# Regrouping the plain and rounded products of a feed-forward in rows

**Trace summary.** The page is one execution under the profiler, slowest core; times in us unless marked ns, Lnnn a source line. Parts: engine busy times, 40 slices in busy tenths (PEclk is TensorE's granted clock), DMA queues, the critical chain, the costliest instruction groups (busy, mean ns, idle before and its releaser), DMA issues.

```text
span 1539.8 us, 29016 instructions; the slowest of 8 cores (1523.7 to 1539.8 us)
## 1 busy us (share of the span) xinstructions
PE 1361.1 (88%) x12371; PEld 979.7 (64%) x12371; DVE 883.8 (57%) x1118; ACT 673.1 (44%) x1080; POOL 682.7 (44%) x393
## 2 busy tenths in 40 slices
PE   5999999998888888999999999999997787377777
PEld 5887877887777787777777777777753432122222
DVE  5541677676555576876766666777654413433334
ACT  5434656555443366555555555565652221200000
POOL 2457644421456655755565656565620001333320
PEclk9999999998999999999999999999998787699999
DMA  8676644333000268999999998878789999499997
GB/s 242 201 206 195 179 136 138 124 110 110 16 17 17 80 217 248 273 283 260 264 254 272 254 256 271 267 251 263 258 278 338 332 331 347 148 334 340 333 342 273
DMA packets 121743, 348.55 MB, mean 226 GB/s; under 512 B 7648, under 2 KB 11888, under 8 KB 113296
## 3 DMA queue, kind: packets, MB, share of 16 engines
q1 hardware_dynamic: 106512, 272.23, 57.3%
q0 software_dynamic: 11936, 72.11, 14.5%
q10 hardware_dynamic: 3168, 2.36, 0.6%
HBM read 345.62 MB, written 1.05 MB: 225 GB/s over the span
## 4 chain that ended last, share of the span: by engine, by line
PE 57%; DMA 21%; DVE 13%; ACT 4%; issue 3%; POOL 2%; SPq 0%; ACTq 0%; DVEq 0%; POOLq 0%
PE ps L1191 25%; DMA arena<-v,raw 10%; PE ps L1177 8%; PE ps L838 4%; PE ps L851 4%; PE ps L1102 3%; DMA arena<-w_in 3%; DVE wl L1898 2%; PE ps L906 2%; PE ps L853 2%; POOL wl L726 2%; DMA arena<-w_out 1%; DMA under_u<-w_wq 1%; PE ps L1453 1%; DMA under_w<-w_wq 1%
## 5 line engine op out<-in xcount | busy, mean ns | idle before, releaser
L726 POOL TENSOR_TENSOR wl<-raw,wh 128x1024 fp32r<-128x1024 f32 x121 | 293.0, 2426 | 299.2 <-ACT wh L1482 298.3
L1482 ACT ACTIVATE wh<-raw 128x1024 fp32r<-128x1024 f32 x222 | 227.3, 1054 | 206.9 <-PE ps L1191 72.6
L1898 DVE TENSOR_TENSOR wl<-raw,wh 128x1024 fp32r<-128x1024 f32 x101 | 196.6, 1947 | 78.3 <-ACT wh L1482 78.3
L851 PE MATMUL ps<-uhl,wh 128*128 128x320 f32 (+2 forms) x544 | 162.5, 373 | 25.1 <-DVE uhl L1878 17.4
L1191 PE MATMUL ps<-wh,uhl 128*128 128x512 f32 x472 | 153.5, 406 | 0.7 <-issue 0.7
L2501 DVE SCALAR_TENSOR_TENSOR arena<-arena,ps 128x2048 f32<-128x2048 f32 x32 | 73.2, 2288 | 129.0 <-DMA arena<-v,raw 129.0
L853 PE MATMUL ps<-uhl,wl 128*128 128x160 f32 (+2 forms) x544 | 137.1, 252 | 0.0
L851 PEld LDWEIGHTS ps<-uhl,wh 128*128 128x128 f32 x544 | 106.3, 195 | 33.8 <-issue 20.6
L1453 PE MATMUL ps<-arena,xT 128*32 128x512 f32 x256 | 118.8, 607 | 0.8 <-ACT xT L1842 0.8
L838 PE MATMUL ps<-uhl,wh 128*128 128x256 f32 x544 | 110.3, 304 | 0.2 <-DVE wl L1898 0.2
L853 PEld LDWEIGHTS ps<-uhl,wl 128*128 128x128 f32 x544 | 107.7, 198 | 0.3 <-issue 0.2
(11 more groups left out here) (426 smaller groups left out, 2868.3 us busy)
## 6 DMA issues: line engine op xcount, KB each, us to landing
raw<-w_gu SPq DMA_DIRECT2D x30, 1024.0 KB, 8.3
under_u<-w_gu SPq DMA_DIRECT2D x30, 1024.0 KB, 8.2
arena<-w_gu SPq DMA_DIRECT2D x28, 1024.0 KB, 8.4
raw<-w_z SPq DMA_DIRECT2D x54, 512.0 KB, 4.4
raw<-w_qkv SPq DMA_DIRECT2D x48, 512.0 KB, 4.9
raw<-w_out SPq DMA_DIRECT2D x32, 512.0 KB, 4.6
arena<-w_down SPq DMA_DIRECT2D x16, 1024.0 KB, 6.1
raw<-w_down SPq DMA_DIRECT2D x14, 1024.0 KB, 5.6
```

What stands on the lines that cost most here:

```text
L726: pool.tensor_tensor(w_lo(g), raw_of(g), w_hi(g).bitcast(F32), ALU.subtract).then_inc(lo_by["pool"], 1)
L851: pe.matmul(bank(b)[:, at:at + 2 * n].rearrange("p (n t) -> p n t", n=2), w_hi(g)[:, tile_c], pair[:, :, k0 + c, cols], start=first and c ...
L1482: act.activation(w_hi(g), raw_of(g), ACT.Copy).then_inc(hi_ready, 1)
L1898: dve.tensor_tensor(w_lo(g), raw_of(g), w_hi(g).bitcast(F32), ALU.subtract).then_inc(lo_by["dve"], 1)
```

**Old kernel.**

- time, median of three runs: 1555.07 us (1538.24 to 1557.7)
- the profiled execution's own time: 1541.74 us
- its span on the slowest core: 1539.8 us
- TensorE matmuls, busy: 1361.1 us (88%)
- VectorE, busy: 883.8 us (57%)
- ScalarE, busy: 673.1 us (44%)
- GpSimd, busy: 682.7 us (44%)
- rounded products of the feed-forward (line 1191) in the chain that ended last: 25%
- plain products of the feed-forward (line 1177) in that chain: 8%

**Reference program.**

```python
u = rms_norm(h, norm2_g[l])
gate, up = jnp.split(u @ w_gate_up[l], 2, axis=-1)
h = h + (jax.nn.silu(gate) * up) @ w_down[l]
```

**Change tried.** In a gate or up block the four steps' plain products all come first and their rounded products after them. In the very first block, whose normalised rows are still being made, it is the other way round. The product of the pair before is turned back between the two. In a down block the steps go in groups of three, three, two and three: the plain products of a group, then its rounded ones; the turn lies between the plain and the rounded products of the second group.

```diff
+GU_STEPS = ((0, 1, 2, 3),)
+DOWN_STEPS = ((0, 1, 2), (3, 4, 5), (6, 7), (8, 9, 10))
...
+            def gate_up(n, half, s, rounded):
+
+                k0, g, fresh = 4 * s, G0 + PAIR_U * n + UKT * half + 2 * s, n == half == 0
+                if rounded:
+                    rounded_rows(2 * half, g, lambda k: UN[:, 0, k0 + k, :], lambda k: UN[:, 1, k0 + k, :],
+                                 s == 0, s == 3, each=DT + k0 if fresh else None)
+                    return
+                arrived(g)
+                if fresh:
+                    pe.wait_ge(res_ready, DT)
+                plain_rows(2 * half + 1, g, lambda k: U_LAST[:, k0 + k, :], s == 0, s == 3)
+
...
-                    for s in range(4):
-                        k0 = 4 * s
-                        g = G0 + PAIR_U * n + UKT * half + 2 * s
+                    for steps in GU_STEPS:
                         fresh = n == half == 0
-                        if not fresh:
-                            arrived(g)
-                            plain_rows(2 * half + 1, g, lambda k: U_LAST[:, k0 + k, :], s == 0, s == 3)
-                        rounded_rows(2 * half, g, lambda k: UN[:, 0, k0 + k, :], lambda k: UN[:, 1, k0 + k, :],
-                                     s == 0, s == 3, each=DT + k0 if fresh else None)
-                        if fresh:
-                            if s == 0:
-                                pe.wait_ge(res_ready, DT)
-                            plain_rows(1, g, lambda k: U_LAST[:, k0 + k, :], s == 0, s == 3)
-                        if n and s == 2 and half == 0:
+                        for s in () if fresh else steps:
+                            gate_up(n, half, s, False)
+                        if n and half == 0 and steps[-1] == 3:
                             turn_product(n - 1)
+                        for s in steps:
+                            gate_up(n, half, s, True)
+                        for s in steps if fresh else ():
+                            gate_up(n, half, s, False)
...
-                for s in range(PAIRS):
-                    if b == 0:
-                        pe.wait_ge(gu_ev, s + 1)
-                        pe.wait_ge(gh_ready, 2 * s + 2)
-                    k0 = 4 * s
-                    arrived(D0 + BLOCK_U * b + 2 * s)
-                    plain_rows(2 * (b % 2) + 1, D0 + BLOCK_U * b + 2 * s, lambda k: G_LAST[:, k0 + k, :], s == 0,
-                               s == PAIRS - 1)
-                    rounded_rows(2 * (b % 2), D0 + BLOCK_U * b + 2 * s, lambda k: gh[:, k0 + k, :],
-                                 lambda k: gl[:, k0 + k, :], s == 0, s == PAIRS - 1)
-                    if s == 2 and b == 0:
-                        turn_product(PAIRS - 1)
-                    elif s == 2:
-                        turn_down(b - 1)
+                for steps in DOWN_STEPS:
+                    for s in steps:
+                        if b == 0:
+                            pe.wait_ge(gh_ready, 2 * s + 2)
+                        arrived(D0 + BLOCK_U * b + 2 * s)
+                        plain_rows(2 * (b % 2) + 1, D0 + BLOCK_U * b + 2 * s,
+                                   lambda k: G_LAST[:, 4 * s + k, :], s == 0, s == PAIRS - 1)
+                    if steps == DOWN_STEPS[1]:
+                        if b == 0:
+                            turn_product(PAIRS - 1)
+                        else:
+                            turn_down(b - 1)
+                    for s in steps:
+                        if b == 0:
+                            pe.wait_ge(gu_ev, s + 1)
+                        rounded_rows(2 * (b % 2), D0 + BLOCK_U * b + 2 * s, lambda k: gh[:, 4 * s + k, :],
+                                     lambda k: gl[:, 4 * s + k, :], s == 0, s == PAIRS - 1)
```

**Forecast.** It took TensorE, busy 100.00 of 100 us at full clock, to set the time, with DMA keeping up. Saved trips of 38 us less 23 us of waits gave 15 us, hence 1531 us, range 1512 to 1548.

**Effect.** Slower: a run takes 1.5% more time than it did.

| | before | after |
|---|---|---|
| median | 1553.86 us (1538.24 to 1557.7, 4 runs) | 1571.24 us (1569.96 to 1572.57, 4 runs) |
| ratio after / before, 95% interval | | 1.0154 (1.0108 to 1.0200) |
| span of the profiled execution, slowest core | 1539.8 us (core 4) | 1570.7 us (core 2) |

The kernel became 1.5% slower by this ratio; the medians differ by 17.4 us, 1.1%, as the four runs of before lie between 1538.24 and 1557.7 us. In some executions the cores of one die show a lower granted clock and the time is longer; all ratios, and the medians given for the experiments, are of the other executions, and rows of core 2 are of a die not disturbed in this way. Line 1191 of before is 1193 after, 1177 is 1179, the turn's 1199 is 1201.

What follows compares the result with a forecast made beforehand.

Steps and rivals of the forecast that it cites:

- Fewer trips between plain and rounded products: Gate, up and down steps: 132 trips become 38; 94 saved at 0.4 us take 38 us off TensorE's path.
- The wait for the product: At the moved turn after the gate block's plain products: TensorE waits some 2.4 us in ten pairs, 23 us given back.
- The rival named for a slower end: Fourth step's weights and eight raw units 1.5 us late per 22 blocks: 33 us, about 1565 us; over 2% slower: 0.05.

**Why the prediction was wrong.**

The prediction was 1531 us, which takes 15 us off a level of about 1546 us that it doesn't state; the kernel became 1.54% slower by the ratio, about 24 us (the medians differ by 17 us). The main cause of the measured outcome: the turn of the previous pair's product (its transposes on TensorE) was moved to a place where the product isn't ready, and TensorE idles there 35.1 us in ten waits on the slowest core; in or just behind nine of these waits its clock also falls from 2.4 to 1.2 GHz, which costs some 14 us more. With the turn put back behind the third rounded step, and nothing else altered, the kernel ran at 0.9904 of the time before; with VectorE making the product ahead of a low part and the turn left alone, at 0.9929.

Point by point, on the slowest core:

- **Fewer trips between plain and rounded products: right, a little too large.** The prediction took 0.4 us for each of 94 saved trips into the plain products and back, 38 us. With the turn put back, a pair took 30.2 us instead of 32.3 us with six trips fewer, 0.35 us a trip; down took 8.4 us less with 28 fewer, 0.30 us a trip. Together 66 x 0.35 + 8.4 = 31.5 us.
- **The wait for the product: the mechanism right, the size wrong.** The prediction said that TensorE would wait 2.4 us in ten pairs, 23 us; it waited 35.1 us. It carried the product's moment over from the profile before, where every low part of VectorE found its engine idle and took 2.6 us. But rounded steps without plain ones between them free a pair of units every 2.76 us instead of 3.98 us, and VectorE and GpSimd then work without a break: a low part of VectorE takes 3.4 us, and the last one ahead of the product starts late as well. The product came 7.3 us after ScalarE's conversions began, not 5.6 us. This is the step that failed first: a delay read from the old rhythm was used in the new one, and the term came out 12 us too small.
- **The clock: missing from the sum.** Before, TensorE had no pause from one turn to the next and its clock stood at 1.00 there; the prediction priced the wait as idle time alone. This is the second step that failed, a term put at nothing. Behind one of these waits the granted clock was 0.50, and the first rounded step took 4.72 us instead of 2.76 us. With the wait filled by matmuls that nothing needs, the clock stayed at 1.00 and gate and up took 13.7 us less. The Trainium skill, in "TensorE: Matmul & The Clock Gate", Part 1, says that the clock is gated to half unless the array has been busy lately; the trace agrees, with 1.00 ahead of the wait and 0.50 behind it.
- **The start of the stage: missing too.** From the first rounded gate product to the first turn took 45.8 us before and 49.2 us after, though the turn now comes three rounded steps earlier, 8.3 us, and only one group of plain products later. Besides the first wait for a product (3.9 us), this stretch holds waits of 3.0 us for raw transfers, where there were none, and of 3.8 us without a releaser that the profile names, where there were 0.9 us. Behind the waits for raw transfers the granted clock was 0.64 from 622 to 627 and 0.68 from 627 to 632 us. At least 2.9 us of waits for raw transfers stand here on every core of the four kernels with grouped gate and up steps, and none on any core of the kernel before or of the one with grouped down blocks alone, so the grouping makes them. The DMA share of 0.12 from 612 to 617 us fits the very first block, whose plain products now come last and hold its raw units until then; no run changed that block alone.
- **The rival named for a slower end didn't happen as named.** It had late low parts and late raw units in each of 22 blocks, 33 us. The waits for raw units came to 3.0 us, 2 in number, both at the start of the stage, and late low parts showed through the product, not at the rounded products of these blocks.

The sum in gate and up on this core: all waits of TensorE came to 44.3 us, 35.1 us of them for the product, against 0.9 us before, so 43.4 us more. The half clock cost about 20 us by estimate: 16 us are the excess of the nine stretches between the ten turns over 34.0 us, which a pair takes with the wait and the clock at 1.00; some 3 us lie behind the waits for raw transfers and 1.4 us behind the last turn, where the clock stood at 0.50. The trips gave 23 us back. 43.4 + 20 - 23 = 40 us, of 41.8 us measured. The down part gave 8.4 us back. The profiled core is 35.6 us later than the same core before; the medians differ by less.

**What to carry to other kernels.**

When an order of work is changed, a wait for another engine can't be placed by the old profile's moments alone: first ask how fast that engine's own queue will be fed in the new order, and what stands ahead of the awaited instruction in its program. A pause of a few microseconds on the engine that sets the time is to be priced with the slow matmuls behind it, not only with its length. A regrouping that saves switches is worth little until every producer whose result is wanted in between has been moved as well; here either of two moves of a few lines turned 1.5% slower into 0.7 to 1.0% faster.

**What the runs showed of the hardware.**

VectorE and GpSimd slow each other in the low parts. Over the whole run of the changed kernel (core 2) the shortest low part of VectorE took 1211 ns and the shortest of GpSimd 2341 ns; with both at work all the time, from 851.96 to 859.73 us, each took some 3.4 us, close to the two added, 3.55 us. The Trainium skill, in "SBUF — State Buffer", section "SBUF: two separate sides", says that a VectorE operation with two inputs in SBUF and a GpSimd operation lock a shared port for a whole instruction and take turns; these numbers agree with it.

A fall of the clock didn't follow every wait: on core 2 the waits of 3.82 us ahead of 788.89 and 3.78 us ahead of 825.33 us were followed by transposes of 1.11 us, but on core 0 a wait of 3.82 us ahead of 888.57 us by transposes of 0.66 us at a granted clock of 1.00. A trip from the full array to four column tiles and back cost 0.30 to 0.35 us here.
